# Hybrid encoder block on eight cores: the first norm by token blocks, the attention mask as a product on VectorE, and the second half of the rotary work on GpSimd alone

## What was changed

Five things are edited together.

1. **First norm by blocks.** `x` is loaded by token block, three DMAs each (3, 2 and 3 channel chunks; rows of 2 KB). For each block ACT squares 3 chunks, DVE 2 and Pool 3 (128 x 1536, 128 x 1024, 128 x 1536) into a single buffer `sqb`; PE sums them (8 matmuls, banks 6 and 7), ACT makes the factor, DVE writes 8 pieces of `hT`. In group 0 the first 16 projection units go block by block, four chunks each, the sums of the next block stand behind the first unit of the present one, and each matmul of a first unit waits for its own piece of `hT`.
2. **Angles once.** Positions are loaded as 128 x 256, angles and sines are computed on 128 x 256, written to an internal DRAM table and read back with repetition into the two 128 x 2048 tables (8 DMAs). The matrix of ones is set by Pool, the constants are loaded in two parts, and the taps later.
3. **Mask.** The two identity matmuls go; scores start their banks themselves. The mask is now 0 or 1, and DVE multiplies the exponentials of a step with it in place (128 x 1024, bf16, both operands in SBUF; signalled as `s_mk`).
4. **Weighted sums** run two steps behind the scores, no longer one.
5. **Second half of heads.** All three operations of a `turn` are Pool's for odd `hi`; DVE has none of them between its attention steps.

```diff
+X_PARTS = [(0, 3), (3, 5), (5, 8)]
+def unit(g, k):
+    if g == 0 and k < 16:
+        return CHUNKS[0][k % 4], k // 4
+    return CHUNKS[k // 16][k // 4 % 4], k % 4
...
 def sp_program(e):
-        for c in range(8):
-            e.dma_start(out=xall[c], in_=xT[c * 128:(c + 1) * 128, :]).then_inc(s_x[c], 16)
+        for tb in range(NT):
+            for i, (c0, c1) in enumerate(X_PARTS):
+                e.dma_start(out=xall[:, c0:c1, tk(tb)], in_=x4[:, c0:c1, tk(tb)]).then_inc(s_x[tb][i], 16)
...
 def pe_program(e):
+        def norm_sums(tb):
+            if tb >= 2:
+                e.wait_ge(s_ln1, tb - 1)
+            for i, (c0, c1) in enumerate(X_PARTS):
+                e.wait_ge((s_sq1, s_sq1v, s_sq1p)[i], tb + 1)
+                for c in range(c0, c1):
+                    mm = e.matmul(psb[6 + tb % 2], lhsT=ones_m, rhs=sqb[:, c, :], start=(c == 0), stop=(c == 7))
             mm.then_inc(s_ss1, 1)
...
+                        if g == 0 and i < 16 and i % 4 == 0:
+                            e.wait_ge(s_h, 8 * tb + kc + 1)
...
+                    if g == 0 and i < 12 and i % 4 == 0:
+                        norm_sums(i // 4 + 1)
...
-                for hh in range(2):
...
-                    e.matmul(psb[2 * (n % 2) + hh], lhsT=cm[:, M_ID:M_ID + 128], rhs=m, start=True, stop=False)
...
             def weighted_sums(n):
                 st = STEPS[n]
-                e.wait_ge(s_p, n + 1)
+                e.wait_ge(s_mk, n + 1)
...
-                if n > STEP0[g]:
-                    weighted_sums(n - 1)
+                if n >= STEP0[g] + 2:
+                    weighted_sums(n - 2)
...
 def dve_program(e):
+        norm_squares(0)
+        first_norm(0, 0, 8)
+        norm_squares(1)
...
+                if g == 0 and k < 12 and k % 4 < 2:
+                    first_norm(tb + 1, 4 * (k % 4), 4 * (k % 4) + 4)
+                if g == 0 and k < 8 and k % 4 == 1:
+                    norm_squares(tb + 2)
...
-                if 1 <= n - STEP0[g] <= 4:
-                    turn(2 * g + 1, n - STEP0[g] - 1)
...
+                    add_up(n - 2)
+                if n < STEP0[g + 1]:
+                    st = STEPS[n]
+                    e.wait_ge(s_p, n + 1)
...
+                    e.tensor_tensor(out=p, in0=p, in1=m, op=ALU.mult).then_inc(s_mk, 1)
...
 def pool_program(e):
+            if hi % 2 == 1:
+                c = ctab[:, cols] if d == 1 else residues(ctab, d)[:, nr * q:nr * q + nr, :]
+                e.tensor_tensor(out=a, in0=x, in1=c, op=ALU.mult).then_inc(s_xc, 1)
             e.wait_ge(s_ys, 4 * hi + q + 1)
             e.wait_ge(s_xc, 4 * hi + q + 1)
             e.tensor_tensor(out=x, in0=rb, in1=a, op=ALU.add).then_inc(s_ro, 1)
```

More of the change, by code:

```diff
@@ L208, in build_program @@
     sg_t = fv(8192, 1024).rearrange("p (a t) -> p a t", a=2)
[L209 to L212, removed]
+    xall = fv(0, 16384).rearrange("p (c t) -> p c t", c=8)
+    posi, r2, angk, ang = fv(A_WC, 256).bitcast(I32), fv(A_WC + 256, 256), fv(A_WC + 512, 256), fv(A_WC + 768, 256)
     bo32 = cm[:, M_BO:M_BO + 128]
@@ L239, in build_program @@
     s_vecs, s_cm, s_pos, s_out = sem("vecs"), sem("cm"), sem("pos"), sem("out")
-    s_x = [sem("xin%d" % c) for c in range(8)]
+    s_x = [[sem("xin%d_%d" % (tb, i)) for i in range(3)] for tb in range(4)]
+    s_bd, s_cs, s_tab, s_cw = sem("bd"), sem("cs"), sem("tab"), sem("cw")
     s_w = {k: sem("w%d" % k) for k in range(12)}
@@ L322, in loaded @@
             e.wait_ge(s_w[slot], v)
[L325 to L329, removed]
+        def norm_sums(tb):
[5 more added lines that the diff above has]
+                    mm = e.matmul(psb[6 + tb % 2], lhsT=ones_m, rhs=sqb[:, c, :], start=(c == 0), stop=(c == 7))
             mm.then_inc(s_ss1, 1)
+        e.wait_ge(s_eps, 1)
+        norm_sums(0)
+        e.wait_ge(s_bd, 16)
         for g in range(3):
@@ L632, in act_program @@
             for i in range(32 + 2):
+                if g == 0 and i < 12 and i % 4 == 0:
+                    norm_squares(i // 4 + 1)
+                if g == 0 and i < 12 and i % 4 == 2:
+                    first_norm_factor(i // 4 + 1)
                 if 0 <= i - 1 < 32:
@@ L800, in dve_program, with norm_squares, first_norm @@
         e.tensor_scalar(out=ang, in0=ang, scalar1=-PI, scalar2=PI, op0=ALU.max, op1=ALU.min).then_inc(s_rope, 1)
[L802 to L807 removed]
+        def norm_squares(tb):
+            e.wait_ge(s_x[tb][1], 16)
+            if tb >= 1:
+                e.wait_ge(s_ss1, tb)
+            e.tensor_tensor(out=sqb[:, 3:5, :], in0=xall[:, 3:5, tk(tb)], in1=xall[:, 3:5, tk(tb)], op=ALU.mult).then_inc(s_sq1v, 1)
+        def first_norm(tb, c0, c1):
+            if c0 == 0:
+                e.wait_ge(s_rstd, tb + 1)
+            for c in range(c0, c1):
+                e.scalar_tensor_tensor(out=hT[:, c, tk(tb)], in0=xall[:, c, tk(tb)], scalar=vecs[:, V_N1W + c:V_N1W + c + 1],
                                        in1=rstd1[:, tk(tb)], op0=ALU.mult, op1=ALU.mult).then_inc(s_h, 1)
[L809 removed]
+        norm_squares(0)
+        first_norm(0, 0, 8)
+        norm_squares(1)
         for g in range(3):
@@ L829, in dve_program @@
                 u = g * 32 + k
[L830 removed]
+                j, tb = unit(g, k)
                 if g > 0 and k == 0:
@@ L1004, in turn, with norm_squares @@
             e.tensor_tensor(out=x, in0=rb, in1=a, op=ALU.add).then_inc(s_ro, 1)
-        e.dma_start(out=cm, in_=cm_d).then_inc(s_cm, 16)
-        e.memset(eps_col, EPS).then_inc(s_eps, 1)
+        def norm_squares(tb):
+            e.wait_ge(s_x[tb][2], 16)
+            if tb >= 1:
+                e.wait_ge(s_ss1, tb)
+            e.tensor_tensor(out=sqb[:, 5:8, :], in0=xall[:, 5:8, tk(tb)], in1=xall[:, 5:8, tk(tb)], op=ALU.mult).then_inc(s_sq1p, 1)
+        e.memset(eps_col, EPS)
+        e.memset(ones_m, 1.0).then_inc(s_eps, 1)
         for g in range(3):
             for j in CHUNKS[0] + CHUNKS[1]:
-                if g == 0 and j == 4:
-                    e.wait_ge(s_x[7], 16)
+                if g == 0 and j == CHUNKS[1][0]:
+                    for tb in range(3):
+                        norm_squares(tb)
+                    e.dma_start(out=cm[:, 128:NCM], in_=cm_d[:, 128:NCM]).then_inc(s_cm, 16)
                 if g > 0 and j == 0:
@@ L1015, in pool_program @@
                 load_w(j, w_in_c[(g * 4 + j) if j < 4 else (12 + g * 4 + j - 4)])
+                if g == 0 and j == 0:
+                    e.dma_start(out=cm[:, 0:128], in_=cm_d[:, 0:128]).then_inc(s_bd, 16)
+                    e.wait_ge(s_x[0][0], 16)
+            if g == 0:
+                norm_squares(3)
             if g > 0:
```

117 lines of the change are left out of this document (61 added, 56 removed).

## The program it belongs to

```python
h = rmsnorm(x, norm1_w)                     # x: 2048 tokens x 1024 per core
q, k, v, conv_in, gate_logits = split(h @ w_in)
q = partial_rope(rmsnorm(q, q_norm_w), cos, sin)    # 24 heads of 64; 16 of the 64 rows turn
k = partial_rope(rmsnorm(k, k_norm_w), cos, sin)
for g, (window, dilation) in enumerate(((128, 1), (512, 4), (2048, 16))):
    # 8 heads: query i attends i + dilation*j for |j| <= 64
    s = where(valid, q @ k.T * 64 ** -0.5, -1e30);  p = exp(s - max)
    o, lse = p @ v / sum(p), max + log(sum(p))
attn = sum over the three groups, weighted by softmax(lse)
u = silu(layernorm(depthwise_conv(a * sigmoid(b), 31 taps)))
x = x + (gate_a * (attn @ w_o) + gate_b * (u @ w_pw)) @ w_out
x = x + (silu(h2 @ w_g) * (h2 @ w_u)) @ w_ffn_out          # h2 = rmsnorm(x, norm2_w)
```

## Baseline

| | |
|---|---|
| median of 3 runs | 1307.65 us (1307.36 to 1308.79) |
| the profiled execution | 1306.71 us on the device; span of its slowest core, core 3, 1304.8 us |
| spans of the 8 cores | 1298.0 to 1304.8 us, granted clock 0.984 to 0.987 |
| busy in the span | PE 1203.6 us (92%), DVE 519.3 (40%), ACT 514.2 (39%), POOL 220.2 (17%) |
| the chain that ended last | PE 71%, ACT 7%, DMA 5%, DVE 5%, issue 5%, POOL 3% |
| stages up to the convolution (start to start) | start to 69.6; rest of projection 0 to 125.5; attention 0 to 205.8; projection 1 to 269.2; attention 1 to 353.3; projection 2 to 416.8; attention 2 to 484 us |

### Its profile

One profiled execution on the slowest core, in us unless ns is written; L12 is line 12 of the kernel. 1 busy time (PEld: TensorE's weight loads), 2 busy tenths in 40 slices (PEclk: granted clock), 3 DMA queues, 4 the chain that ended last, 5 costly groups with the idle time before them and its releaser, 6 DMA issues.

```text
span 1304.8 us, 20013 instructions; the slowest of 8 cores (1298.0 to 1304.8 us)
## 1 busy us (share of the span) xinstructions
PE 1203.6 (92%) x7208; PEld 584.4 (45%) x7208; DVE 519.3 (40%) x644; ACT 514.2 (39%) x756; POOL 220.2 (17%) x222
## 2 busy tenths in 40 slices
PE   2599999979999789996899999999999999999998
PEld 0144564446644564442344444444444444444443
DVE  3834333544435657427222334431134212342134
ACT  3688567955598372256223232421100111001110
POOL 0103400341004514015321313010000100001000
PEclk9999999999999989998899999999999999999999
DMA  9602502125112401365430011251210522103217
GB/s 273 133 17 52 87 11 38 28 50 82 33 24 56 75 13 33 61 107 108 146 64 1 2 64 47 52 97 33 44 22 1 87 44 33 33 1 67 47 60 199
DMA packets 37886, 79.00 MB, mean 61 GB/s; under 512 B 3744, under 2 KB 9888, under 8 KB 36256
## 3 DMA queue, kind: packets, MB, share of 16 engines
q0 software_dynamic: 19888, 37.53, 17.3%
q1 hardware_dynamic: 17904, 40.19, 11.8%
HBM read 93.22 MB, written 8.39 MB: 78 GB/s over the span
## 4 chain that ended last, share of the span: by engine, by line
PE 71%; ACT 7%; DMA 5%; DVE 5%; issue 5%; POOL 3%; SPq 2%; ACTq 0%; DVEq 0%; POOLq 0%
PE ps_all L596 12%; PE ps_all L578 11%; PE ps_all L581 11%; PE ps_all L370 5%; PE ps_all L493 4%; PE ps_all L544 4%; PE ps_all L485 3%; DMA arena<-arena 3%; PE ps_all L355 3%; DMA arena<-xT 2%; ACT arena L644 2%; PE ps_all L471 2%; PE ps_all L385 2%; PE ps_all L496 2%; ACT arena L647 2%
## 5 line engine op out<-in xcount | busy, mean ns | idle before, releaser
L355 PE MATMUL ps_all<-arena 128*128 128x512 bf16 x768 | 185.5, 386 | 14.0 <-DVE arena L807 13.8
L765 ACT ACTIVATE arena<-ps_all 128x512 f32<-128x512 f32 x88 | 52.6, 598 | 356.3 <-PE ps_all L578 356.3
L578 PE MATMUL ps_all<-arena 128*128 128x512 bf16 x704 | 166.3, 379 | 2.3 <-DVE arena L965 2.3
L581 PE MATMUL ps_all<-arena 128*128 128x512 bf16 x704 | 166.3, 379 | 0.0
L965 DVE TENSOR_TENSOR arena<-ps_all,arena 128x512 bf16<-128x512 f32 x88 | 60.8, 692 | 236.7 <-PE ps_all L581 235.4
L596 PE MATMUL ps_all<-arena 128*128 128x512 bf16 x704 | 152.4, 379 | 0.0
L355 PEld LDWEIGHTS ps_all<-arena 128*128 128x128 bf16 x768 | 75.4, 99 | 109.3 <-issue 22.7
L838 DVE SCALAR_TENSOR_TENSOR arena<-ps_all,vecs_sb,arena 128x512 bf16<-128x512 f32 x96 | 72.0, 750 | 103.1 <-ACT arena L647 103.0
L578 PEld LDWEIGHTS ps_all<-arena 128*128 128x128 bf16 x704 | 68.8, 98 | 85.6 <-issue 2.8
L370 PE MATMUL ps_all<-arena 128*128 128x256 bf16 (+1 forms) x848 | 102.0, 281 | 4.5 <-ACT arena L657 4.5
L581 PEld LDWEIGHTS ps_all<-arena 128*128 128x128 bf16 x704 | 68.9, 98 | 83.1
(11 more groups left out here) (110 smaller groups left out, 1383.0 us busy)
## 6 DMA issues: line engine op xcount, KB each, us to landing
arena<-w_fi POOLq DMA_DIRECT2D x44, 256.0 KB, 4.5
arena<-xT SPq DMA_DIRECT2D x8, 1024.0 KB, 24.7
arena<-w_in_c POOLq DMA_DIRECT2D x32, 256.0 KB, 11.5
outT<-arena SPq DMA_DIRECT2D x32, 256.0 KB, 2.9
arena<-arena SPq DMA_DIRECT2D x24, 256.0 KB, 6.9
arena<-xT SPq DMA_DIRECT2D x3, 2048.0 KB, 11.5
arena<-w_fo POOLq DMA_DIRECT2D x22, 256.0 KB, 11.0
arena<-arena SPq DMA_DIRECT2D x32, 128.0 KB, 2.8
```

The costliest lines, as they stand in the source:

```text
L355: mm = e.matmul(psb[i % 4], lhsT=wsl[:, j, kc, :], rhs=hT[:, kc, tk(tb)], start=(kc == 0), stop=(kc == 7))
L578: mm = e.matmul(GT, lhsT=wff[:, sg, kc, :], rhs=hT[:, kc, tk(tb)], start=(kc == 0), stop=(kc == 7))
L581: mm = e.matmul(UP, lhsT=wff[:, sg + 1, kc, :], rhs=hT[:, kc, tk(tb)], start=(kc == 0), stop=(kc == 7))
```

## On the chip

Faster: a run takes 1.5% less time than it did.

| | before | after |
|---|---|---|
| median | 1308.22 us (4 runs) | 1287.85 us (1287.3 to 1290.15, 4 runs) |
| ratio | | 0.9847, 95% interval 0.983 to 0.9864 |
| span of the slowest core | 1304.8 us | 1286.3 us (core 7) |
| granted clock of the cores | 0.984 to 0.987 | 0.970 to 0.977 |
| attention stages 0, 1, 2 | 80.3, 84.1, 67.5 us | 72.7, 77.5, 72.0 us |

The kernel became 20 us faster where 34 were forecast; 1287.85 lies inside the range of 1258 to 1293. All ratios here leave disturbed runs out, so a median beside a ratio can differ from it. Before, attention 2 begins with the value matmuls at 416.4 and not at 416.8, hence 67.5 and not 67.2 us.

A forecast was written before the change was run, and what follows sets the result against it. PE was taken to set the attention step, with three long waits beside it and idling at the start. Terms -17 - 11.5 - 11.2 + 5.9 = -33.8 took 1306.7 to 1272.9, a median of 1274 us; range 1258 to 1293.

The forecast's parts named there:

- Start: Before attention 0: norm by blocks moves the 17th projection unit from 93.2 to 76 us, -17 us.
- 12.7 to 14.4; I take 13.5: Start: time in us from the first unit of one block to that of the next, summed over a chain of operations.
- x is no bound: Start: 2 MB of x every 13.5 us is slower than what landed, so loading does not limit the blocks.
- The collisions of the pieces with Pool's squares: Start: VectorE's hT pieces and Pool's squares delay each other, up to 3.8 us per collision; half taken first.
- The bounds of 71 to 86: Start of the 17th unit: 71 without collisions and with warm sums, 86 with all collisions and cold sums.
- The angles through DRAM: Start: angles on 256 columns and the table through DRAM cost nothing, as Pool first needs it at some 85 us.
- Mask, 0.70: Attention steps: VectorE's mask product takes 0.70 us; PE steps become 1.88, 1.97 and 2.82 in groups 0, 1, 2.
- Steps beside Pool: First halves of groups 0 and 1: Pool's turns slow masks, so about 8 steps take 2.55 and 2.75 us.
- the light lock: Rival: VectorE and Pool share ports without holding each other up, masks cost PE nothing; 1260 us, chance 0.13.
- Scatter: Group 1, half 0: the scatter, 6 us behind Pool's turns, lands just in time, so PE does not wait.
- 11.5 and 11.2: Attention groups 0 and 1: forecast gains in us from shorter steps and no waits for a gather.
- Group 2, +5.9: Last attention group: Pool's four turns last 7.1 us longer ahead of the last scatter, half 1 gives 3.3 back; +5.9 us.

The follow-up runs named there:

- The short chain: Changed kernel with PE's sums of the next block behind a block's second unit, and four hT pieces before, four after, the first unit's scaling: 0.9781.
- Pool's turns alone: Kernel before with only part 5, all three operations of odd-half turns on Pool: 0.9953, 6.1 us faster.
- the loads behind the scatter: Changed kernel, with Pool waiting for the odd half's scatter before issuing the next weight loads: 0.9712, about 1270.5 us.
- The three parts alone: Kernel before with parts 1 and 2 (0.9936), with parts 3 and 4 (0.9905), and with part 5 (0.9953), each run separately.
- the odd turns shared: Changed kernel without part 5, odd-half cosine products back on VectorE in attention steps 1 to 4: 0.9853.

## Looking back

### Why the prediction was right or wrong

The direction and the range held. Of four terms one was near, and three were off, two of them by errors of opposite sign; that the sum stayed inside the range is in part luck.

- **Start, -17, measured -8.5.** The step that failed is the chain from block to block, "12.7 to 14.4; I take 13.5". The three periods were 17.8, 15.7 and 16.1. The first waited for x: block 1 had landed only at 28.9 (Pool's square of it begins at 28.92, and waited 10.36 for it), against "x is no bound". The other two lie in the queue shown above: the chain left out that Ln and Exp of the unit before, and the second unit's square, stand in ScalarE's queue between the sums and the pieces, and the sums came cold. The short chain shows it for the last period: 12.1 us with these out of the way. The collisions of the pieces with Pool's squares, which made up most of the bounds, were small. The bounds of 71 to 86 did hold 84.15, though by its own terms the lower one is 69.4. The angles through DRAM, costed at nothing, did cost nothing: Pool's first turn, at 95.7, waits for its gather.
- **Mask, 0.70.** Measured 0.69, and the steps 1.87 and 2.83 for 1.88 and 2.82; in group 1 1.89 for 1.97. The Trainium skill (VectorE: DVE Perf Modes, The perf-mode tier table) has two bf16 columns per cycle for such a product, and the trace now agrees: 1024 columns in 0.69.
- **Steps beside Pool, "a step takes 2.55 and 2.75".** This failed, and the light lock, given 0.13, was right about group 0, where PE had no idle time while the turns ran, and nearer than the sum in group 1, with steps of 2.29 between 1.97 and 2.75. Pool's four turns took 18.1 us and not 20.5 (without masks beside them 15.1, from 134.48 to 149.6 in the run with Pool's turns alone), and each mask there cost VectorE at most 1 us more, for which it had room. The Trainium skill (GPSIMD Engine Reference, Key points) says that the two engines share their SBUF interfaces; the trace shows both slowed, and neither shut out for a whole turn. With the loads behind the scatter, group 1 took 70.4, 13.7 less than before for the 11.2 forecast, and group 0 69.4, 10.9 less with its stall, and 65.1 on core 3 without it, some 15 less for the 11.5 forecast.
- **Scatter, "6 us behind the turns, lands just in time".** This failed and more than used up that gain. It took 10.8, because Pool's weight loads go out in the same microsecond, and PE's waits of 6.8 and 6.6 and the cold matmuls behind them (the row of 156 to 163 us has a clock of 0.65, below) were in no rival. The slow landing could have been read before, in the chain of the kernel before (first row below); the forecast took some 6 us for the scatters of groups 0 and 1. Groups 0 and 1 gave 7.6 and 6.6 where 11.5 and 11.2 were forecast.
- **Group 2, +5.9, measured +4.4.** Right in kind and nearly in size: the wait is 15.5 for "some 14". The turns took 19.7 and not 22 us, 4.8 more than before and not 7.1, but began 0.9 later in the stage.

The scatter in the chain of before; and two stretches of the changed kernel, behind the first wait and after it (PE's clock is the third number from the end):

```profile
442.27 10.46 DMA arena<-arena
```

```profile
156.00:163.00 7.00, 6.88 (x80) 4.38 (x80) 3.13 (x5) 3.25 (x5) 0.00 (x0) 0.65 0.86 160
163.00:170.00 7.00, 7.00 (x103) 4.71 (x98) 4.49 (x8) 4.73 (x8) 0.00 (x0) 1.00 0.01 2
```

The sum: -8.5 - 7.6 - 6.6 + 4.4 = -18.3, with the span at -18.5. The three parts alone gave 8.4, 12.4 and 6.1 us, 27 in all, and together 20: the run with the odd turns shared says that the third adds nothing to the other two, because what it saves in waits for VectorE PE spends waiting for the scatter. What stays open: whether x could land earlier, and why PE stalls for 2.0 us in one attention stage of the run with the loads behind the scatter.

### What to carry to other kernels

When a step gets faster, look at each transfer that ends just behind it, take its duration from the slowest row of that transfer and not the typical one, and ask which queue issues something else in the same microsecond: one wait ahead of eight weight loads was worth nearly as much as the whole change. A chain that runs over four engines is to be written down from each engine's order, with what stands ahead of every link; here the order of the sums, the factor and one scaling was worth 8.6 us, 4 of them in the last block. An edit that takes away a wait (here the sums two steps behind) can be what makes another pay: the mask without it made the whole change 1.4% slower than no change.

### What the runs showed of the hardware

- Pool's square of 128 x 1536 took 2.74 us, where three of its products of 128 x 512 take 3 x 1.26. The square reads one tensor for both operands; whether that is why wasn't tried.
- The second DMA of a scatter, beside eight weight loads of 256 KB from Pool's queue took 10.5 to 10.8 us in the changed kernel, and 5.2 to 5.4 with the loads behind it.
- VectorE's mask takes 0.69, and beside Pool up to 1.66 in group 0 and 1.90 in group 1. Over four turns VectorE still kept a step of 1.87 in group 0, and of 2.29 in group 1, where an addition of 1.1 stands in each step.
- PE's matmuls of 0.38 spaced 0.665 apart, as the pieces come, were followed by cold sums in the changed kernel: eight in 3.2 to 3.6 us, 1.89 where full units preceded them. It was not always so: one such set took 2.13 (at 45.74, in the run with the loads behind the scatter).
